# Attention outputs with the values stationary, four heads' weights moving, and the reciprocal sums on the diagonal that transposes them

### What is the reference?

```python
def gqa_attend(q, k, v, sink=None, mask=None):      # in essence
    s = einsum(q, k) * HEAD_DIM ** -0.5             # four query heads share one k, v
    if mask is not None: s = where(mask, s, NEG_INF)
    if sink is not None: s = concatenate([s, sink]) # one more logit per head, with no value
    p = softmax(s)
    return einsum(p, v)                             # the sink's share is dropped

ya = gqa_attend(qa, k_all, v_all)                   # kind 0
yw = gqa_attend(qw, k_band, v_band, sink, win_mask) # kind 1
m = ga * (ya @ w_branch[0]) + gh * (yh @ w_branch[1]) + gw * (yw @ w_branch[2])
```

### Which lines change?

The unit of work becomes the pair. VectorE computes both maxima of a pair and releases ScalarE once; after both exponentials it takes the reciprocals of the two sums and writes them onto two diagonal matrices (the identity times the reciprocal). TensorE multiplies the exponentials by that diagonal in place of transposing them with the identity, so they come out transposed and normalised. VectorE copies the first head's result and ScalarE the second's, two key blocks at a time. Once a group is complete, TensorE computes the outputs with the values (128 keys x 64) stationary and the four heads' weights (128 x 512) moving, each key/value head in its own half of TensorE's columns and of the bank's partitions; ScalarE copies the bank to YT. The YA transposes and VectorE's normalising are gone. The channels come out in another order, so two of the three branch weights are loaded in another order of rows, by two DMAs of 64 partitions each. The diff, cut (bookkeeping of banks and names left out; the removed lines of ScalarE, VectorE and TensorE stand in the listing above and are left out too):

```diff
@@ attention_steps
-    units = attention_units(l)
-    pairs = [units[i:i + 2] for i in range(0, len(units), 2)]
+    pairs = attention_pairs(l)
     steps = []
-    for i in range(len(pairs) + LAG_O + 2):
+    for i in range(len(pairs) + LAG_O):
         if i < len(pairs):
-            steps += [("S", *u) for u in pairs[i]]
-        if 0 <= i - LAG_O < len(pairs):
-            steps += [("O", *u) for u in pairs[i - LAG_O]]
+            steps.append(("S", *pairs[i]))
         if 0 <= i - LAG_PT < len(pairs):
-            steps += [("PT", *u) for u in pairs[i - LAG_PT]]
-        j = i - LAG_O - 1
-        if 0 <= j < len(pairs) and pairs[j][1][2] == HEADS - 1:
-            steps.append(("YAT", *pairs[j][1][:2]))
+            steps.append(("PT", *pairs[i - LAG_PT]))
+        if 0 <= i - LAG_O and pairs[i - LAG_O][2] == 3:
+            steps.append(("O", *pairs[i - LAG_O][:2]))
     return steps
...
@@ tiles
-        PB = R3[:, 6144:7680].rearrange("p (t n) -> p t n", t=3)
-        PTB = R3[:, 7680:9216].rearrange("p (t n) -> p t n", t=3)
+        PB = [a.rearrange("p (t n) -> p t n", t=2) for a in
+              (R3[:, 6144:7168], YA[:, :, :].rearrange("p a n -> p (a n)"))]
+        PTB = [a.rearrange("p (j g r n) -> p j g r n", j=2, g=2, r=4) for a in
+               (TMP[:, :, :].rearrange("p a n -> p (a n)"), R3[:, 7168:9216])]
+        DIAG = SG[:, :, :, :].rearrange("p a k n -> p (a k n)").rearrange("p (i n) -> p i n", i=4)
...
@@ loads, SyncE
+                    if key[1] == "BR" and key[2] != 1:
+
+                        for g in range(2):
+                            src = w_branch[l, key[2]].rearrange("(g r d) n -> g d r n", g=2, r=4)[g]
+                            dst = slot(key)[HD * g:HD * g + HD, :].rearrange("p (k n) -> p k n", k=CH)
+                            sp.dma_start(dst, src).then_inc(slot_loaded[n % SLOTS], 16)
                         continue
...
@@ ScalarE
+                for s in attention_steps(l):
                     if s[0] == "S":
+                        _, kind, t, r = s
+                        i = pair_no[(l, kind, t, r)]
+                        gr = groups[(l, kind, t)]
                         nk = len(keys_of(t)) * P
+                        act.wait_ge(neg_max, i + 1)
+                        for g in range(2):
+                            key, h = (l, *s, g), 4 * g + r
+                            if i >= 2:
+                                prev = [k for k, v in pair_no.items() if v == i - 2][0]
+                                wait_full(act, (prev[0], "PT", *prev[1:], g))
+                            nm = NMX[:, 2 * (i % 2) + g:2 * (i % 2) + g + 1]
+                            if kind:
+                                link(nc.scalar.activation(AT[:, gr % 2, 2, h:h + 1], SINK[:, l, h:h + 1], ACT.Exp,
+                                                          bias=nm))
+                            link(nc.scalar.activation(PB[i % 2][:, g, 0:nk], bank(key)[:, 0:nk], ACT.Exp, bias=nm,
+                                                      accum_out=AT[:, gr % 2, 1, h:h + 1]),
+                                 bank_free[fill_at[key][0]], fill_at[key][1] + 1)
+                    elif s[0] == "PT":
+                        _, kind, t, r = s
+                        nk = len(keys_of(t))
+                        if r == 0 and groups[(l, kind, t)] > 0:
+                            prev = [k for k, v in groups.items() if v == groups[(l, kind, t)] - 1][0]
+                            if prev[0] == l:
+                                wait_full(act, (l, "O", *prev[1:]))
+                        key = (l, *s, 1)
+                        wait_full(act, key)
+                        for j in range(0, nk, 2):
+                            ins = nc.scalar.copy(PTB[j // 2][:, :, 1, r, :],
+                                        bank(key)[:, j * P:(j + 2) * P].rearrange("p (j n) -> p j n", j=2))
+                            if j == nk - 2:
+                                read(ins, key)
+                            else:
+                                link(ins)
+                    else:
...
@@ VectorE
+                def pair_diagonals(kind, t, r):
+
+                    i = pair_no[(l, kind, t, r)]
+                    gr = groups[(l, kind, t)]
+                    for g in range(2):
+                        wait_read(dve, (l, "S", kind, t, r, g))
+                    tot, inv = AT[:, gr % 2, 1, r:HEADS:4], AT[:, gr % 2, 4, r:HEADS:4]
+                    if kind:
+                        link(tt(AT[:, gr % 2, 3, r:HEADS:4], tot, AT[:, gr % 2, 2, r:HEADS:4], ALU.add))
+                        tot = AT[:, gr % 2, 3, r:HEADS:4]
+                    link(nc.vector.reciprocal(inv, tot))
+                    for g in range(2):
+                        h = 4 * g + r
+                        if i >= 2:
+                            prev = [k for k, v in pair_no.items() if v == i - 2][0]
+                            wait_full(dve, (prev[0], "PT", *prev[1:], g))
+                        link(ts(DIAG[:, 2 * (i % 2) + g, :], ident[:, :], AT[:, gr % 2, 4, h:h + 1], None, ALU.mult),
+                             diag_ready, 2 * i + g + 1)
+
+                def pair_maxima(kind, t, r):
+
+                    i = pair_no[(l, kind, t, r)]
+                    nk = len(keys_of(t)) * P
+                    both = NMX[:, 2 * (i % 2):2 * (i % 2) + 2]
+                    if i >= 2:
+                        prev = [k for k, v in pair_no.items() if v == i - 2][0]
+                        wait_read(dve, (prev[0], "S", *prev[1:], 1))
+                    for g in range(2):
+                        key = (l, "S", kind, t, r, g)
                         wait_full(dve, key)
                         if kind and t < 2:
                             link(tt(bank(key)[:, 0:SEQ], bank(key)[:, 0:SEQ], MASK[:, t, :], ALU.add))
+                        ins = nc.vector.tensor_reduce(both[:, g:g + 1], bank(key)[:, 0:nk], AX_X, ALU.max, negate=True)
+                        if g and not kind:
+                            link(ins, neg_max, i + 1)
                         else:
+                            link(ins)
+                    if kind:
+                        link(tt(both, both, NSINK[:, l, r:HEADS:4], ALU.min), neg_max, i + 1)
+
+                for s in attention_steps(l):
+                    if s[0] == "S":
+                        before = pair_no[(l, *s[1:])] - 1
+                        if before >= pair_no[(l, *attention_pairs(l)[0])]:
+                            pair_diagonals(*[k for k, v in pair_no.items() if v == before][0][1:])
+                        pair_maxima(*s[1:])
+                        if s[1:] == attention_pairs(l)[-1]:
+                            pair_diagonals(*s[1:])
                     elif s[0] == "PT":
+                        _, kind, t, r = s
+                        nk = len(keys_of(t))
+                        if r == 0 and groups[(l, kind, t)] > 0:
+                            prev = [k for k, v in groups.items() if v == groups[(l, kind, t)] - 1][0]
+                            if prev[0] == l:
+                                wait_full(dve, (l, "O", *prev[1:]))
+                        key = (l, *s, 0)
                         wait_full(dve, key)
+                        for j in range(0, nk, 2):
+                            ins = nc.vector.tensor_copy(PTB[j // 2][:, :, 0, r, :],
+                                        bank(key)[:, j * P:(j + 2) * P].rearrange("p (j n) -> p j n", j=2))
+                            if j == nk - 2:
+                                read(ins, key)
+                            else:
+                                link(ins)
 
...
@@ TensorE
+                        _, kind, t, r = s
                         k0, nk = keys_of(t)[0], len(keys_of(t))
+                        for g in range(2):
+                            key = (l, *s, g)
+                            rows = slice(HD * g, HD * g + HD)
+                            wait_bank(pe, key)
+                            full(mm(bank(key)[:, 0:nk * P], QT[rows, kind, r, t * P:(t + 1) * P],
+                                    KT[rows, kind, k0 * P:(k0 + nk) * P], start=True, stop=True), key)
                     elif s[0] == "PT":
+                        _, kind, t, r = s
+                        i = pair_no[(l, kind, t, r)]
+                        for g in range(2):
+                            key = (l, *s, g)
+                            pe.wait_ge(diag_ready, 2 * i + g + 1)
                             wait_bank(pe, key)
+                            for j in range(len(keys_of(t))):
+                                ins = mm(bank(key)[:, j * P:(j + 1) * P], PB[i % 2][:, g, j * P:(j + 1) * P],
+                                         DIAG[:, 2 * (i % 2) + g, :], start=True, stop=True)
                             full(ins, key)
                     else:
                         _, kind, t = s
                         key = (l, *s)
                         wait_bank(pe, key)
```

(84 more changed lines are left out.)

### What does the profiler show before the change?

The page is one execution under the profiler, slowest core; times in us unless marked ns, Lnnn a source line. Parts: engine busy times, 40 slices in busy tenths (PEclk is TensorE's granted clock), DMA queues, the critical chain, the costliest instruction groups (busy, mean ns, idle before and its releaser), DMA issues.

```text
span 1872.2 us, 24080 instructions
## 1 busy us (share of the span) xinstructions
PE 1605.0 (86%) x8241; PEld 1234.7 (66%) x8241; DVE 1114.4 (60%) x1598; ACT 911.3 (49%) x1430; POOL 469.6 (25%) x417
## 2 busy tenths in 40 slices
PE   3969898999999998499999934789799947999994
PEld 1337775776888876377777723686599845777772
DVE  1463344887133245278989845457726556989885
ACT  0242433452333332378888824354345525888882
POOL 0055550000424240201111024760046621011111
PEclk8789998999999999799999966899999968999997
DMA  9861221000132247969999935240024525999993
GB/s 321 327 187 48 88 90 46 1 1 1 46 135 91 93 179 263 368 236 373 379 377 385 369 119 198 102 156 1 1 91 180 202 81 216 364 364 365 365 365 123
DMA packets 88909, 360.30 MB, mean 192 GB/s; under 512 B 9395, under 2 KB 13988, under 8 KB 76276
## 3 DMA queue, kind: packets, MB, share of 16 engines
q1 hardware_dynamic: 76636, 335.46, 48.1%
q0 software_dynamic: 11184, 22.58, 3.9%
q10 hardware_dynamic: 1000, 1.10, 0.2%
HBM read 353.56 MB, written 20.22 MB: 200 GB/s over the span
## 4 chain that ended last, share of the span: by engine, by line
PE 46%; DVE 6%; DMA 4%; ACT 2%; POOL 2%; issue 2%; DVEq 0%; POOLq 0%; SPq 0%; ACTq 0%
PE bank L1941 39%; PE bank L1911 3%; PE bank L2260 2%; DMA xrows<-R 1%; DVE R L1609 1%; PE bank L2270 1%; DMA ring<-in_w_in 1%; DVE HT L1372 1%; DMA R<-yrows,GIDX 1%; DVE NMX L1598 1%; DMA R<-xrows,IDX 1%; PE bank L2033 1%; ACT HT_r L1118 0%; DMA ring<-in_ada_w 0%; DVE X L1900 0%
## 5 line engine op out<-in xcount | busy, mean ns | idle before, releaser
L1941 PE MATMUL bank<-parts_r 128*112 128x512 f32 (+3 forms) x2244 | 546.5, 388 | 8.1 <-ACT R L1302 3.5
L1941 PEld LDWEIGHTS bank<-parts_r 128*112 128x112 f32 (+2 forms) x2244 | 375.0, 175 | 124.6 <-issue 4.6
L1808 DVE TENSOR_TENSOR parts_r<-ring,parts_r 128x1024 fp32r<-128x1024 f32 x288 | 342.5, 1220 | 30.2 <-ACT parts_r L1268 25.3
L1268 ACT CAST parts_r<-ring 128x1024 fp32r<-128x1024 f32 x288 | 300.0, 1053 | 46.6 <-PE bank L1941 41.8
L957 POOL TENSOR_TENSOR parts_r<-ring,parts_r 128x512 fp32r<-128x512 f32 x130 | 177.7, 1367 | 503.0 <-ACT parts_r L1101 495.3
L1941 PE MATMUL bank<-HT_r,parts_r 128*128 128x512 f32 (+1 forms) x752 | 186.3, 339 | 2.1 <-POOL parts_r L957 1.1
L1101 ACT CAST parts_r<-ring 128x512 fp32r<-128x512 f32 x166 | 103.1, 621 | 142.6 <-PE bank L1941 126.0
L1941 PE MATMUL bank<-rows_r,parts_r 128*112 128x512 f32 (+1 forms) x576 | 148.7, 393 | 0.0
L1808 DVE TENSOR_TENSOR rows_r<-ring,rows_r 128x1024 fp32r<-128x1024 f32 x96 | 117.4, 1223 | 48.8 <-ACT rows_r L1268 48.8
L1941 PEld LDWEIGHTS bank<-HT_r,parts_r 128*128 128x128 f32 x752 | 128.9, 190 | 19.7 <-POOL parts_r L957 3.8
L1941 PE MATMUL bank<-X_r,parts_r 128*128 128x512 f32 (+1 forms) x376 | 126.3, 336 | 0.0
(11 more groups left out here) (260 smaller groups left out, 2466.0 us busy)
## 6 DMA issues: line engine op xcount, KB each, us to landing
ring<-in_exp_w SPq DMA_DIRECT2D x96, 2048.0 KB, 9.8
ring<-in_ada_w SPq DMA_DIRECT2D x24, 2048.0 KB, 11.8
ring<-in_w_in SPq DMA_DIRECT2D x22, 2048.0 KB, 8.3
ring<-in_w_branch SPq DMA_DIRECT2D x6, 2048.0 KB, 8.6
ring<-in_w_out SPq DMA_DIRECT2D x4, 2048.0 KB, 7.8
ring<-in_w_in SPq DMA_DIRECT2D x4, 1024.0 KB, 13.4
xrows<-R SPq DMA_DIRECT2D x6, 512.0 KB, 14.4
X<-in_x SPq DMA_DIRECT2D x2, 1024.0 KB, 12.4
```

Of the source, the lines that this page charges most:

```text
L1268: nc.scalar.copy(WP[b][:, 0, :], src).then_inc(chunk_high, 1)
L1808: tt(WP[b][:, 1, :], src, WP[b][:, 0, :].bitcast(F32), ALU.subtract).then_inc(chunk_low, 1)
L1941: ins = mm(dst, a[p], b[q], start=(first and i == 0), stop=(last and i == 2))
```

### What were the times without the change?

| | before |
|---|---|
| median of three executions | 1867.85 us (1865.75 to 1880.62) |
| profiled execution, device time | 1873.97 us |
| its span | 1872.2 us |
| mean granted TensorE clock | 0.919 |
| TensorE (PE) busy | 1605.0 us, 86% |
| VectorE (DVE) busy | 1114.4 us, 60% |
| ScalarE (ACT) busy | 911.3 us, 49% |
| attention, layer 0 | about 307 to 419 us |
| attention, layer 1 | about 1263 to 1341 us |
| PE / DVE / ACT busy in 306 to 440 us | 121.05 / 99.43 / 63.17 us of 134, DMA share 0.00 |
| PE / DVE / ACT busy in 1262 to 1340 us | 69.33 / 61.17 / 32.65 us of 78, DMA share 0.01 |

### What did the forecast say?

The prediction took VectorE and ScalarE working in turns in attention, with TensorE about even, to set the pace; some 35 us from full groups and 15 to 20 from half-key ones, discounted to +45, gave 1912 us, range 1886 to 1938.

### Faster or slower?

Slower: a run takes 3.8% more time than it did.

The changed kernel takes 1939.3 us (median of four executions, 1929.7 to 1941.4) against 1866.8 us for the kernel before (four executions): a ratio of 1.038, 95% interval 1.032 to 1.043. It is slower by about 72 us. The profiled execution took 1941.22 us of device time, its span is 1939.4 us, 67.2 more than before; the other 5 us of the 72 are scatter, as the profiled execution of the kernel before lay 7 us above its median and this one 2.

The account below looks back on a forecast made before the run.

Parts of the forecast that it names:

- TensorE about even: TensorE in attention: transposes +1.0 us a pair, outputs 3.9 us against 8.1 for four pairs; about 0.5 us less in 17.
- The turns, 4.1 us unmasked and 5.9 masked: VectorE and ScalarE alternate in each attention pair: 4.1 us unmasked, about today's pace; 5.9 against 5.0 for masked window pairs.
- The pace before: Masked pairs of the kernel before: VectorE busy 17.54 of 20 us over four pairs, so 5.0 us a pair.
- The output block, +3 us unmasked and +2 masked: Once a group in attention, copies wait for the output block: about +3 us unmasked, +2 masked.
- The sum: Whole kernel: eight full groups lose some 35 us, four half-key groups perhaps 15 to 20, discounted to +45.
- The strongest way to the other side: Attention turns overlap and VectorE's shorter list gives 3 us a masked group: 1855 us; no chance of its own given.

### Why was the prediction right in its mechanism and short in its size?

The kernel became slower by 72 us, for two reasons. The main one: VectorE makes the diagonals (the identity times the reciprocal sums) after both exponentials of a pair and before the next pair's maxima, and ScalarE is released only after both maxima, so the two engines work in turns. With the diagonals made from the sums of the pair before, which were already there, and all other work left in place, the kernel took 1893.7 us, 46 less than the changed kernel's 1939.3 (its outputs are scaled by the wrong sums, so it shows the cost of the wait and is no remedy as it stands). The second: the outputs of four pairs come in one block on TensorE, and the next pair's scores and copies wait for it. With three quarters of a full block's products left out it took 1909.4 us, 30 less. With both it took 0.997 of the time of the kernel before.

- **TensorE about even.** Right for the terms that it named. A pair's transposes went from 1.04 to 2.05 us (+1.0 was forecast), the output block takes 3.66 us (3.9 forecast) where the outputs took four times 2.02. The two column halves do run together: eight products of 512 columns took 3.66 us, where eight on four column strips took 1.92 in the kernel before. The Trainium skill, "TensorE: Matmul & The Clock Gate", Part 3, says that products placed on different 32x32 tiles of the array run concurrently; the trace agrees for halves of 64 columns, with those 3.66 us. What the forecast left as it was is the scores: the two heads' products, side by side before, now mostly run one after the other. TensorE was busy with them for 58.1 us of the two stages before and for 78.3 after. All its busy time there rose from 184.3 to 220.5 us, at a lower clock; at about the old clock, with the diagonals made from the sums of the pair before, it was 197.6, of which 72.3 for scores. This decided nothing in the changed kernel, since TensorE no longer set the pace. That the transposes doubled mattered little as well: with plain transposes under the same wait the kernel took 1931.6 us, 8 less. TensorE had 40 us less to do at full clock (1.0 us in 32 pairs, 0.5 us in 16), but its busy time fell by 11 alone, to 209.1, as its granted clock fell to 0.72 and 0.76.
- **The turns, 4.1 us unmasked and 5.9 masked.** Right: the steady pairs took 4.07 and 6.05 us (the terms given for the masked pair add up to 6.0). The two diagonals took 0.61 us and the reciprocal 0.17, against 0.6 for all three in the estimate. The pace before, put at 5.0 us for a masked pair, was 4.8: four pairs took 19.3 us. The pair's single release of ScalarE is a good part of it: released per head, the kernel took 1907.0 us, 32 less.
- **The output block, +3 us unmasked and +2 masked.** Right unmasked (7.20 for 4.07, +3.1), too small masked: of the four masked pairs with a block one took 7.40 us and the others 8.03, 8.75 and 10.3, 2.6 us above 6.05 in the mean. At the start of the slow ones, or just ahead of them, TensorE ran at the lower of its clocks: before the pair of 10.3 us the eight diagonal products took 3.78 us in place of 2.05 and the first half of the block 3.11 in place of 1.94, at a granted clock of 0.50 from 408.9 to 415.7 us. Against 7.40 in all four that is about 5 us, an estimate from these periods.
- **The sum.** This is the step that failed. The terms gave some 35 us for eight full groups (those of four key blocks) and 15 to 20 for four half-key groups, 50 to 55 in all, and the prediction then "discounted" them to 45 with no row to rest on. Undiscounted, the forecast would have been 1917 to 1922 us. From first exponential to first exponential the trace after shows 41.3 us more for the full groups and 21.8 for the half-key ones, 64.5 with the starts of the two stages. So the terms were short as well, and most of that lies in the masked full groups: 0.9 us a pair and 2 us a block make some 22 us for four of them, and they lost 31.0, through the slow pairs over the blocks and the faster pace of before. The unmasked ones were put at 12 and lost 10.3. The half-key groups lost more than 20 (a window pair there went from 2.47 to 4.15 us). The 1939.3 us lie 1.3 above the range's upper end of 1938.
- **The strongest way to the other side**, that the turns overlap after all and VectorE's shorter list brings 1855 us: it did not happen. VectorE's list in fact got barely shorter (163.3 us of busy time in the two stages before, 157.3 after), as diagonals took the place of what was moved to ScalarE. And with the turns overlapped a masked pair still took 4.54 us, no less than the 4.33 of before; even with the output block cut to one key block besides, the kernel took 1868.0 us.

### What carries over to other kernels?

When a step takes a result of engine B back to engine A ahead of A's next independent work, add up the ring, not each engine's list: here no engine was full after the change, and the ring of maxima, exponentials and diagonals gave 4.07 and 6.05 us, within 3% of what was added up for it beforehand. Release the partner as early as its first input is there: per head in place of per pair, that brought 32 us. Taking the feedback one step late would open the ring; the 46 us above were measured with sums of the wrong pair, and a correct version, which would have to use each result one pair later, was not run. Mind a block of work that others wait for: 3.66 us in one piece held up a copy for 4.02 us. Whether the same work spread over the pairs would be hidden, no run shows. A sum from rows that says more than one likes is not to be discounted without a row.

### What did the runs show of the hardware?

The granted clock of TensorE fell as its work thinned out: 0.93 and 0.94 in the two attention stages before, 0.85 and 0.85 after, 0.72 and 0.76 with plain transposes, and back to 0.92 and 0.94 with the diagonals made from the sums of the pair before, where the same work ran closer together. Steady pairs did not notice, since TensorE was not in their ring; output blocks did: with plain transposes one took 3.68 us for its first eight records, at a granted clock of 0.50, and 1.93 for its last eight, at 0.99. So a cheaper operation on an engine that waits can lower its clock just before the one stretch where its speed counts.

A transpose of a 128x128 fp32 block took half the time of the product of such a block with a diagonal, 1.04 to 1.09 us for eight against 2.05 (both at full clock). The Trainium skill, "Perfetto Trace Analysis", Transposes, says: "Ensure logical transpose operations use transpose, as opposed to a standard matmul." The durations agree; the kernel's time hardly moved with it (1931.6 for 1939.3 us), as the steady pairs stayed at 4.07 and 6.05 us.
